# Transposes and a final addition moved from VectorE to TensorE and ScalarE in a chunked delta-rule kernel

**Profile.** One profiled execution on the slowest core, in us unless ns is written; L12 is line 12 of the kernel. 1 busy time (PEld: TensorE's weight loads), 2 busy tenths in 40 slices (PEclk: granted clock), 3 DMA queues, 4 the chain that ended last, 5 costly groups with the idle time before them and its releaser, 6 DMA issues. The chain is left out here.

```text
span 4420.3 us, 80391 instructions
## 1 busy us (share of the span) xinstructions
PE 4036.2 (91%) x30036; PEld 3367.6 (76%) x30036; DVE 2574.8 (58%) x3235; ACT 2139.1 (48%) x4198; POOL 2055.8 (47%) x1527
## 2 busy tenths in 40 slices
PE   6689999999999969999999999979999599978879
PEld 2378888788788858888888888867887488866657
DVE  2244544544544558888888888866664532248853
ACT  3246655655656645555555555542111511158821
POOL 1245565555556547777777777752110421200032
PEclk8799999999999989999999999989999699998889
DMA  5345455555455466777766777754443323355144
GB/s 221 102 127 164 148 160 160 149 159 159 143 162 164 147 192 197 203 202 201 203 202 202 203 201 201 202 188 175 172 174 129 100 109 113 140 209 203 68 145 136
DMA packets 777424, 733.23 MB, mean 166 GB/s; under 512 B 111905, under 2 KB 703265, under 8 KB 760417
## 3 DMA queue, kind: packets, MB, share of 16 engines
q1 hardware_dynamic: 684032, 681.48, 49.4%
q10 hardware_dynamic: 93056, 47.19, 3.6%
HBM read 483.12 MB, written 245.33 MB: 165 GB/s over the span
## 5 line engine op out<-in xcount | busy, mean ns | idle before, releaser
L610 PE MATMUL pj_bank<-h_hi,pj_whi 128*128 128x512 f32 (+1 forms) x1920 | 726.7, 378 | 14.5 <-POOL pj_first L596 14.5
L610 PE MATMUL pj_bank<-h_lo,pj_whi 128*128 128x512 f32 (+1 forms) x1920 | 707.9, 369 | 0.0
L1387 ACT ACTIVATE dc_R<-dc_psE 128x256 f16<-128x256 f32 x864 | 284.8, 381 | 435.0 <-PE dc_psE L1270 434.8
L977 DVE RECIPROCAL pj_acc<-pj_acc 128x2304 f32<-128x2304 f32 x16 | 232.8, 14553 | 375.3 <-ACT pj_acc L883 375.3
L610 PEld LDWEIGHTS pj_bank<-h_hi,pj_whi 128*128 128x128 f32 x1920 | 363.4, 189 | 81.3 <-POOL pj_first L596 15.0
L610 PEld LDWEIGHTS pj_bank<-h_lo,pj_whi 128*128 128x128 f32 x1920 | 363.6, 189 | 66.2 <-issue 8.5
L766 POOL TENSOR_TENSOR pj_BD<-pj_E,pj_gi 128x512 f32<-128x512 f32 x144 | 158.7, 1102 | 541.0 <-ACT pj_E L917 540.8
L1450 DVE TENSOR_TENSOR dc_Y<-dc_psY,dc_pick 128x256 f16<-128x256 f32 x864 | 324.8, 417 | 145.6 <-PE dc_psY L1255 140.0
L914 ACT ACTIVATE pj_E<-pj_E,pj_gi 128x128 f32<-128x128 f32 x576 | 183.9, 392 | 452.2 <-DMA pj_gi<-scratch_gates 452.1
L610 PE MATMUL pj_bank<-h_hi,pj_first 128*128 128x512 f32 (+1 forms) x960 | 353.8, 369 | 0.0
L610 PE MATMUL pj_bank<-h_hi,pj_wlo 128*128 128x512 f32 (+1 forms) x960 | 353.8, 369 | 0.0
(11 more groups left out here) (281 smaller groups left out, 10633.4 us busy)
## 6 DMA issues: line engine op xcount, KB each, us to landing
dc_dd<-scratch_decays SPq DMA_DIRECT2D x288, 256.0 KB, 5.2
dc_tm<-scratch_tm SPq DMA_DIRECT2D x288, 192.0 KB, 2.4
pj_E<-scratch_cgrow SPq DMA_DIRECT2D x288, 128.0 KB, 3.7
scratch_decays<-pj_E SPq DMA_DIRECT2D x144, 256.0 KB, 3.8
scratch_decays<-pj_BD SPq DMA_DIRECT2D x144, 256.0 KB, 3.7
dc_fm<-scratch_fm SPq DMA_DIRECT2D x288, 128.0 KB, 3.2
dc_egr<-scratch_egrow SPq DMA_DIRECT2D x288, 128.0 KB, 3.7
scratch_o<-dc_ob SPq DMA_DIRECT2D x288, 128.0 KB, 3.6
```

The source lines that it names most:

```text
L610: i = pe.matmul(self.bank[blk][:, 0:n], l[b][:, k, :], r[:, k, at:at + n], start=(m == 0), stop=(m == 3 * KT - 1))
L977: dve.reciprocal(acc[:, 0:TOK], acc[:, 0:TOK]).then_inc(s["recip"], 1)
L1387: act.activation(all_cols(R[q][p], l, True), split4(quart(bE[p]), l), ACT.Copy).then_inc(eR[p], 1)
```

**Timings so far.**

| | before |
|---|---|
| measured time, median of 3 | 4425.21 us (4422.08 to 4428.16) |
| profiled execution | 4422.08 us, span 4420.3 us |
| PE busy, whole span | 4036.2 us (91%) |
| DVE busy, whole span | 2574.8 us (58%) |
| ACT busy, whole span | 2139.1 us (48%) |
| in 2100 to 2400 us (inside the changed stage): PE / DVE / ACT busy | 290.04 / 243.78 / 167.40 us of 300 |
| granted TensorE clock in that stretch | 1.00 |
| first additions into Rf of steps 1 and 72 | at 1620.7 and 2935.4 us |
| ScalarE's copy of a 128x512 output bank (L1402), mean | 621 ns |

**Computes.**

```python
def chunk_gated_delta(q, k, v, g, beta, s0):
    ...
    L = jnp.where(strict, jnp.einsum('bhncd,bhnsd->bhncs', kb, k) * decay, 0.0)
    eye = jnp.eye(C, dtype=jnp.float32)
    rhs = jnp.concatenate([v * beta[..., None], kb * jnp.exp(g)[..., None]], axis=-1)
    sol = lax.linalg.triangular_solve(eye + L, rhs, left_side=True, lower=True, unit_diagonal=True)
    ...
    def step(S, xs):
        qk_i, u_i, w_i, qd_i, kd_i, gl_i = xs
        v_new = u_i - jnp.einsum('bhcd,bhde->bhce', w_i, S)
        o = jnp.einsum('bhcd,bhde->bhce', qd_i, S) + jnp.einsum('bhcs,bhse->bhce', qk_i, v_new)
        S = S * gl_i[..., None, None] + jnp.einsum('bhcd,bhce->bhde', kd_i, v_new)
        return S, o
```

**Modification.** The transpose of the first X and the last addition leave VectorE. TensorE now multiplies each 128x128 matrix of X with the identity (X as the stationary side, so that its transpose comes out) into the Y bank, and ScalarE copies that bank into R. In newton_r TensorE first multiplies R with the identity into the E bank and then accumulates X times YN on it; ScalarE copies the sum into Rf. Both pairs use their E bank for it, where pair 0 used the V bank. The first products stand between level 6 and newton_e; newton_e, newton_r and VectorE's newton go through the pairs as 0, 1, where it was 1, 0.

```diff
-        newton_bank = (bV, bE[1])
...
+                def first(j, q, p):
+
+                    pe.wait_ge(s_x0[p], j + 1)
+                    wait(pe, eY[p], j * LV)
+                    for c in range(4):
+                        m = pe.matmul(comb(bY[p], c), comb(X[q][p], c), id16[:, 0:P], start=True, stop=True)
+                    m.then_inc(pY[p], 1)
+
                 def level_y(j, q, l, p):
                     if l == 1:
                         pe.wait_ge(eF[p], j + 1)
-                        wait(pe, eY[p], j * LV)
                     else:
-                        pe.wait_ge(eR[p], j * LV + l - 1)
+                        pe.wait_ge(eR[p], j * U + l - 1)
...
                     if l == 1:
+                        wait(pe, eR[p], j * U)
                         wait(pe, eX[p], j * U)
-                        if p == 1:
-                            wait(pe, s_Rf[1], j)
...
                 def newton_r(j, q, p):
                     pe.wait_ge(eX[p], j * U + U)
-                    if p == 0:
-                        wait(pe, s_vs[1], j)
-                        wait(pe, s_vn[1], j)
+                    pe.matmul(flat(bE[p]), id16[:, 0:P], flat(R[q][p]), start=True, stop=False)
                     for c in range(4):
-                        m = pe.matmul(comb(newton_bank[p], c), comb(X[q][p], c), comb(YN[p], c), start=True, stop=True)
+                        m = pe.matmul(comb(bE[p], c), comb(X[q][p], c), comb(YN[p], c), start=False, stop=(c == 3))
                     m.then_inc(pR[p], 1)
...
                 def solved(i, p):
                     pe.wait_ge(s_xr[p], i + 1)
-                    pe.wait_ge(s_Rf[p], i + 1)
+                    pe.wait_ge(eR[p], (i + 1) * U)
...
+                    if make:
+                        for p in range(2):
+                            first(i + 2, q, p)
                     if inv:
-                        for p in (1, 0):
+                        for p in range(2):
                             newton_e(j, 1 - q, p)
                     if rec:
                         outputs(i, q, r, 1, 1)
                     if inv:
-                        for p in (1, 0):
+                        for p in range(2):
                             newton_r(j, 1 - q, p)
                 run(pe)
...
+                def first(j, q, p):
+                    act.wait_ge(pY[p], j * U + 1)
+                    wait(act, pR[p], j - 1)
+                    act.activation(R[q][p][:], bY[p][:], ACT.Copy).then_inc(eF[p], 1)
...
+                def last(j, p):
+                    act.wait_ge(pR[p], j + 1)
+                    wait(act, p_v[p], j)
+                    act.activation(Rf[p][:], bE[p][:], ACT.Copy).then_inc(eR[p], 1)
...
+                    if make:
+                        for p in range(2):
+                            first(i + 2, q, p)
                     if rec:
                         outputs(i, 1)
+                    if inv:
+                        for p in range(2):
+                            last(j, p)
                 run(act)
...
-                def first(j, q, p):
-
-                    dve.wait_ge(s_x0[p], j + 1)
-                    wait(dve, pR[p], j - 1)
-                    wait(dve, s_Rf[p], j - 1)
-                    dve.transpose(flat(R[q][p]), flat(X[q][p])).then_inc(eF[p], 1)
-
-                def last(j, q, p):
-                    dve.wait_ge(pR[p], j + 1)
-                    wait(dve, p_v[p], j)
-                    dve.tensor_tensor(Rf[p][:], newton_bank[p][:], R[q][p][:], ALU.add).then_inc(s_Rf[p], 1)
...
-                        if rec and l == 1:
-                            last(i, q, 0)
...
-                        if make and l in (5, 6):
-                            first(i + 2, q, l - 5)
                     if inv:
-                        for p in (1, 0):
+                        for p in range(2):
                             newton(j, p)
-                        last(j, 1 - q, 1)
                 run(dve)
```

More of the change, by code:

```diff
@@ L1049, in phase_delta_core @@
             par("s_" + x) for x in ("vb", "xr", "vs", "vn", "Sd", "S", "ob", "out"))
-        s_Rf, s_const, s_id = par("s_Rf"), sem("dc_const"), sem("dc_idle")
+        s_const, s_id = sem("dc_const"), sem("dc_idle")
         flat = lambda t: t[:].rearrange("p d h t -> p (d h t)")
@@ L1273, in newton_e @@
                 def newton_e(j, q, p):
-                    pe.wait_ge(eR[p], j * LV + LV)
+                    pe.wait_ge(eR[p], j * U + LV)
                     pe.wait_ge(eX[p], j * U + LV)
@@ L1448, in level @@
                 def level(j, l, p):
-                    dve.wait_ge(pY[p], j * LV + l)
+                    dve.wait_ge(pY[p], j * U + 1 + l)
                     dve.tensor_tensor(all_cols(Y[l - 1][p], l, True), split4(quart(bY[p]), l),
```

**After the run.** The kernel now needs 0.61% more time.

| | before | after |
|---|---|---|
| measured time, median of 4 runs each | 4423.66 us | 4452.44 us |
| ratio | | 1.0061 (95% interval 1.0049 to 1.0075) |
| profiled execution | 4422.08 us, span 4420.3 us | 4466.34 us, span 4464.6 us |
| PE / DVE / ACT busy in 2100 to 2400 us | 290.04 / 243.78 / 167.40 us | 293.82 / 202.93 / 199.20 us |

The profiled execution after is 14 us above its own median, so its span is not set against the span of before; the changed stage alone is.

A forecast was written before the change was run, and what follows sets the result against it. The prediction took TensorE's queue to bound the chunk-recurrence stage: 0.9 - 0.3 - 0.25 is +0.3 us a step, over 72 steps about +20 us, taken as +17 us for possible overlap, giving 4442 us, range 4424 to 4462.

The forecast's parts named there:

- TensorE sets the pace: Chunk-recurrence stage, 72 steps of 18.5 us: TensorE busy 290 of 300 us, so only its queue counts in a step.
- The new products cost about 0.9 us a step: TensorE's queue each step: eight transposing products about 0.45 us, two 512-column identity products another 0.45 us.
- The right side of pair 0: Level 2: second state product loses about 0.25 us to the right side, held behind VectorE's 0.68 us addition, now removed.
- The wait of 0.30 us before newton_e closes: End of a step: new products fill newton_e's 0.30 us wait for ScalarE's last X copy; pair 0 now goes first.
- the first reason: End of a step: the new transposing products stand exactly in the 0.30 us wait before newton_e and fill it.
- The rest of VectorE's relief ends no wait of TensorE: Chunk-recurrence stage: beyond the right side's gain, VectorE's lost work, 2 us a step, ends no TensorE wait.
- ScalarE's copies bring no new wait: Four new 0.6 us copies fall into ScalarE's idle stretches; the last ends about 0.2 us before level 1 overwrites its bank.
- +0.3 us a step, +20 us, cut to +17 us for issue that may overlap: 4442 us: Sum over 72 steps: 0.9 - 0.3 - 0.25, about +20 us, taken as +17 us because some issue may overlap.
- The other side, about 4411 us if the handoffs set the step: Products hide in gaps, shorter VectorE queue brings level products forward 0.2 us a step: about 4411 us; chance of faster 0.17.

**Why the prediction was right, and where its steps missed.**

The main cause: TensorE's queue sets the step of the changed stage, and the change put 0.88 us of products a step into it and took 0.56 us of its waits out. The eight transposing products take 0.44 us and the two identity products 0.44 us in the trace after; the stage's step grew by 0.32 us (1340.0 against 1317.2 us over 71 steps), 24.6 us in all of the measured 28.8. The two waits were one of 0.30 us before newton_e and one of 0.26 us before the second state product. Leaving the identity products out, with all else kept, gave 27.9 us back (4424.5 us; 30.0 us inside the stage); leaving three in four of the transposing products out gave 24.8 us back (4427.6 us; 23.5 us inside the stage).

- *TensorE sets the pace, and what VectorE and ScalarE gain or lose counts only through its waits.* Right. VectorE lost 41 us of work in a stretch of 300 us and ScalarE gained 32, yet the stage followed TensorE's products.
- *The new products cost about 0.9 us a step.* Right: 0.88 us. At the granted clock of 1.00 (2.4 GHz) a product of 128 columns took 55 ns of the queue (0.44 us over eight) and one of 512 columns 0.22 us. The Trainium skill, page "TensorE: Matmul & The Clock Gate", section "Back-to-back issue gap", puts a sustained stream at about 81 ns for 128 columns and 131 ns for 512, and an isolated gap at N / 2.4 + 2.5 ns; this trace agrees with the second and not with the first. By the sustained figures the eight and the two would be an estimated 0.91 us together, nearly the same total with other shares.
- *The right side of pair 0 (VectorE's dc_xr, for which the second state product waits) comes earlier, which is worth 0.25 us a step.* Right: in the trace after that product starts 0.24 us after the level's products, 0.50 before. Moving VectorE's addition for pair 0 behind that right side in the kernel before, with no work taken away, gave 0.25 us a step and 17.7 us (4410.0 against 4427.8 us).
- *The wait of 0.30 us before newton_e closes because the new products stand there and fill it, and because pair 0 goes first.* The amount was right, the first reason wrong; as far as it rested on that reason, the amount was luck. With one in four of the products left there was still no wait, and the 0.33 us that were left out came back in full; with the new order alone, and no new products, the wait was gone too. So the order closes the wait, and the products buy nothing in it.
- *The rest of VectorE's relief ends no wait of TensorE.* True of the waits of the kernel before, but it misses one that the new order opens. With the new order alone, in the kernel before, the wait before newton_e closed, but level 1's weight loads then waited 0.33 us a step for VectorE's masking, behind the addition for pair 1. The stage became only 0.05 us a step shorter, and the time shows no change (4423.1 against 4427.8 us, ratio 0.9994 with an interval of 0.9985 to 1.0004). In the changed kernel that addition has left VectorE, and this wait is not in its trace. This is relief that counts, though no wait of the kernel before showed it.
- *ScalarE's copies bring no new wait; the last ends 0.2 us ahead.* Right as to the wait; the margin in the trace after was 0.53 us (the last copy ends at 2204.37, the product that overwrites its bank starts at 2204.90).
- *+0.3 us a step, +20 us, cut to +17 us for issue that may overlap: 4442 us.* The term that was mis-sized is this cut and the rounding before it. The unrounded terms, 0.9 - 0.3 - 0.25 = 0.35 us over 72 steps, make 25 us; the stage became 24.6 us longer, and the 0.88 us of new products less 0.56 us of waits are the 0.32 us a step in full. No overlap shows. The measured 4452.4 us lay in the range of 4424 to 4462. The last 4 us lie outside the stage, and the runs do not tell them from scatter: against the kernel before as measured beside the four experiments (4427.8 us over 25 runs) the changed kernel is 24.7 us slower.
- *The other side, about 4411 us if the handoffs set the step.* It falls with the two runs that left products out: with ScalarE's copies and the order as they were, the stage went down by 0.42 and 0.33 us a step, nearly what TensorE's queue no longer issued (0.44 and 0.33 us).

What stays untried: whether the products would have filled the wait before newton_e in the old pair order.

**What to carry to other kernels.**

Where one engine's queue is nearly full, price a move of work by that queue's new starts less the waits of that queue that it ends, and do not discount a sum that the starts support. Before work is moved to the full engine, try the order on the one that it waits for: here a reordering on VectorE gave 0.25 us a step for nothing, while the whole change cost 0.32. A change in order can also open a wait that no row of the kernel before shows; where one part closes a wait and another keeps the next from opening, the parts have to be tested alone and together.

**What the runs showed that was not expected.**

Reordering the pairs closed a wait of 0.30 us before newton_e and opened one of 0.33 us for the weight loads at level 1 of the next step. By starts the first gave TensorE's products 0.28 us a step and the second took 0.17 us of it away; the stage became only 3.4 us shorter, and the time does not show it (4423.1 against 4427.8 us, ratio 0.9994). Also, on ScalarE two 128x512 copies in a row, each 0.60 us long, took 1.08 us together: in this queue a copy cost nearer to 0.5 us than its listed duration.
